# A transformer block pair with PEER and a grouped MoE: tokens turned into the banks of the MoE sums, routing on the unnormalized x, rows collected inside their own pass

## The diff under test

- The router matrix is multiplied once by the gain g4, and the router works on xT itself; the arg-max and the top two don't need the norm's factor, and the two exponentials get it as their scale. h4T, its eight scaled copies and the sums over features on TensorE are gone.
- After each chunk of the output projection, TensorE does the router's part for the chunk before it and turns that chunk of xT straight into banks 4 to 7, where the MoE outputs are then added. x3 and its copies are gone. ScalarE takes squares and the scaled rows h4 from these banks; the gain is applied when the collected rows leave PSUM (four ScalarE instructions in place of one).
- The rows of pass p are collected at the start of pass p itself.
- At the end ScalarE squares straight from the banks, the first 128 tokens from the moment their part is added, the tables for the square root are loaded ahead, and the output is scaled from PSUM and stored in four parts instead of two.

```diff
 
-            act.wait_ge(x3_ready, 1)
-            nc.scalar.activation(sq4, xT, ACT.Square).then_inc(rms_sq, 1)
-            act.wait_ge(rms_sum, 6)
-            nc.scalar.activation(rstd4, bank[7][:, 0:T], ACT.Sqrt, bias=epsc, scale=1.0 / D)\
-              .then_inc(rms_root, 1)
+            nc.scalar.activation(lam2[:, 0:1], epsc, ACT.Sqrt)
             act.dma_start(final_g, final_g_d).then_inc(small_here, 16)
 
-            act.wait_ge(route_done, 1)
-            nc.scalar.activation(route_fm, bank[4][:, 0:T], ACT.Copy).then_inc(logits_out, 1)
-            for g in range(8):
-                act.wait_ge(tokens_turned, 4 + g + 1)
-                to = h4 if g < 4 else x3
-                nc.scalar.activation(to[:, (g // 2) % 2, (g % 2) * 512:(g % 2 + 1) * 512],
-                                     bank[g % 4][:, :], ACT.Copy).then_inc(tokens_out, 1)
+            def mean_root(t):
+
+                own(nc.scalar.activation(ms_eps[:, t:t + 1], ms4[:, t, 1:2], ACT.Identity, bias=epsc, scale=1.0 / D))
+                return nc.scalar.activation(rstd4[:, t:t + 1], ms4[:, t, 0:1], ACT.Sqrt, bias=ms_eps[:, t:t + 1],
+                                            scale=1.0 / D)
+
+            for h in range(2):
+                if h == 1:
+                    act.wait_ge(route_done, 1)
+                    nc.scalar.activation(route_fm, bank[0][:, 0:T], ACT.Copy).then_inc(logits_out, 1)
+                act.wait_ge(tokens_turned, 4 + 2 * h + 2)
+                for t in range(NT):
+                    ins = nc.scalar.activation(h4[:, t, h * 512:(h + 1) * 512], bank[4 + 2 * t + h][:, :], ACT.Square,
+                                               accum_out=ms4[:, t, h:h + 1])
+            own(ins)
+            for t in range(NT):
+                ins = mean_root(t)
+            ins.then_inc(rms_root, 1)
+            act.wait_ge(h4_ready, 1)
+            for t in range(NT):
+                for h in range(2):
+                    nc.scalar.activation(h4[:, t, h * 512:(h + 1) * 512], bank[4 + 2 * t + h][:, :], ACT.Copy,
+                                         scale=rstd4[:, t:t + 1]).then_inc(tokens_out, 1)
             act.wait_ge(route_exp, 1)
-            nc.scalar.activation(gex, gex, ACT.Exp)
-            nc.scalar.activation(pw[:, :, 1:2], pw[:, :, 0:1], ACT.Exp).then_inc(route_expd, 1)
+            for t in range(NT):
+                nc.scalar.activation(gex[:, t], gex[:, t], ACT.Exp, scale=rstd4[:, t:t + 1])
+                ins = nc.scalar.activation(pw[:, t, 1:2], pw[:, t, 0:1], ACT.Exp, scale=rstd4[:, t:t + 1])
+            ins.then_inc(route_expd, 1)
 
             def rows_left(nth):
 
                 act.wait_ge(x_built, nth)
-                nc.scalar.activation(XT[:, 0:4].rearrange("p k t -> p (k t)"), bank[1][:, :],
-                                     ACT.Copy).then_inc(xt_ready, 1)
-
-            def gate_and_rows(p):
-
+                for k in range(4):
+                    ins = nc.scalar.activation(XT[:, k], bank[1][:, k * P:(k + 1) * P], ACT.Copy,
+                                               scale=small[:, SM["g4"]][:, k:k + 1])
+                ins.then_inc(xt_ready, 1)
+
+            def moe_pass(p):
+
+                rows_left(p + 1)
                 act.wait_ge(gu_done, p + 1)
                 nc.scalar.activation(sg, bank[0][:, 0:FF], ACT.Silu).then_inc(silu_ready, 1)
-                rows_left(p + 2)
...
-                nc.scalar.activation(h4[:, t], x3[:, t], ACT.Square, accum_out=ms4[:, t:t + 1])\
-                  .then_inc(act_step, 1)
-                steps[0] += 1
-                act.wait_ge(act_step, steps[0])
-                nc.scalar.activation(ms4[:, t:t + 1], ms4[:, t:t + 1], ACT.Sqrt, bias=epsc, scale=1.0 / D)\
-                  .then_inc(rms_root, 1)
+                act.wait_ge((x4_ready, comb_done)[t], n_over + GROUPS)
+                for h in range(2):
+                    ins = nc.scalar.activation(squares[:, t, h * 512:(h + 1) * 512], bank[4 + 2 * t + h][:, :],
+                                               ACT.Square, accum_out=ms4[:, t, h:h + 1])
+                own(ins)
+                mean_root(t).then_inc(rms_root, 1)
 
 
...
 
+            link(v.tensor_tensor(routeW, routeW, bc(small[:, SM["g4"]], 2, NG + NE), ALU.mult))
...
-                ins = v.tensor_tensor(x_, x_, bank[1 + n][:, :].rearrange("p (k t) -> p k t", k=2), ALU.add)
-            ins.then_inc(x3_ready, 1)
-
-            dve.wait_ge(rms_root, 6)
-            link(v.reciprocal(rstd4, rstd4))
-            for k in range(KD):
-                ins = v.scalar_tensor_tensor(h4T[:, k, :], xT[:, k, :], small[:, SM["g4"]][:, k:k + 1], rstd4,
-                                             ALU.mult, ALU.mult)
-            ins.then_inc(h4_ready, 1)
+                v.tensor_tensor(x_, x_, bank[n][:, :].rearrange("p (k t) -> p k t", k=2), ALU.add)\
+                 .then_inc(x3_ready, 1)
+
             link(v.memset(pad8, low))
             link(v.tensor_copy(before[:, 0:NE], const[:, CN["upper"]][:, 0:NE]))
             link(v.tensor_tensor(before[:, NE:], const[:, CN["upper"]][:, 0:NE], ident[:, 0:NE], ALU.subtract))
             dve.wait_ge(route_done, 2)
-            link(v.tensor_copy(logit, bank[7][:, 0:NT * (NG + NE)].rearrange("p (t e) -> p t e", t=NT)))
+            link(v.tensor_copy(logit, bank[3][:, 0:NT * (NG + NE)].rearrange("p (t e) -> p t e", t=NT)))
...
                 ins = v.max_index(gi8[:, t, :], gm8[:, t, :], pad8[:, t, :])
             link(ins)
             link(v.tensor_copy(gif, gi8))
+            dve.wait_ge(rms_root, 6)
+            v.reciprocal(rstd4, rstd4).then_inc(h4_ready, 1)
...
                 dve.wait_ge(x_built, nth)
-                v.tensor_copy(XT[:, 4:8].rearrange("p k t -> p (k t)"), bank[2][:, :]).then_inc(xt_ready, 1)
+                v.tensor_tensor(XT[:, 4:8], bank[2][:, :].rearrange("p (k t) -> p k t", k=4),
+                                bc(small[:, SM["g4"]][:, 4:8], 2, P), ALU.mult).then_inc(xt_ready, 1)
 
...
             dve.wait_ge(route_done, 5)
-            link(v.tensor_copy(slot_tags, bank[5][:, 0:2 * PASSES].rearrange("p (n a) -> p n a", a=2)))
+            link(v.tensor_copy(slot_tags, bank[3][:, 384:384 + 2 * PASSES].rearrange("p (n a) -> p n a", a=2)))
 
...
                 dve.wait_ge(silu_ready, p + 1)
                 v.tensor_tensor(hid, bank[0][:, FF:2 * FF], sg, ALU.mult).then_inc(hid_ready, 1)
 
                 if not first:
                     dve.wait_ge(comb_done, p)
                 v.tensor_copy(tag_now, tag).then_inc(pass_step, 1)
-                dve.wait_ge(pass_step, 3 * p + 5)
+                dve.wait_ge(pass_step, 3 * p + 3)
                 v.tensor_scalar(comb, count1, tag_now[:, 0:1], tag_now[:, 1:2], ALU.is_equal, ALU.mult)\
                  .then_inc(comb_ready, 1)
-                rows_right(p + 2)
                 dve.wait_ge(hid_turned, p + 1)
...
                 hidden_and_slots(i + GROUPS, slot_tags[:, bass.ds(i + GROUPS, 1)].rearrange("p n a -> p (n a)"))
 
             dve.wait_ge(comb_done, n_over + GROUPS)
+            dve.wait_ge(small_here, 32)
             for t in range(NT):
+                dve.wait_ge(rms_root, 7 + t)
+                link(v.reciprocal(rstd4[:, t:t + 1], rstd4[:, t:t + 1]))
                 for h in range(2):
                     cols = slice(h * 512, (h + 1) * 512)
-                    ins = v.tensor_tensor(x3[:, t, cols], x3[:, t, cols], bank[4 + 2 * t + h][:, :], ALU.add)
-                ins.then_inc(x4_ready, 1)
-            for t in range(NT):
-                dve.wait_ge(small_here, 32)
-                dve.wait_ge(rms_root, 7 + t)
-                link(v.reciprocal(ms4[:, t:t + 1], ms4[:, t:t + 1]))
-                v.scalar_tensor_tensor(x3[:, t], x3[:, t], ms4[:, t:t + 1], final_g,
-                                       ALU.mult, ALU.mult).then_inc(out_ready, 1)
+                    v.scalar_tensor_tensor(y_out[:, t, cols], bank[4 + 2 * t + h][:, :], rstd4[:, t:t + 1],
+                                           final_g[:, cols], ALU.mult, ALU.mult).then_inc(out_ready, 1)
...
                                                  for b in range(2) for t in range(NT)]).then_inc(mixT_done, 1)
             pe.wait_ge(mixT_out, 8)
-            project_fm(pe, C_OUT2, N_OUT, mix2T)
-
-            sums_over_features(pe, sq4, 5)
-            pe.wait_ge(h4_ready, 1)
-            for k in range(KD):
-                q = k % 2
-                ins = mm(bank[4][64 * q:64 * q + NG + NE, 0:T], routeW[:, k, :], h4T[:, k, :],
-                         start=k < 2, stop=k >= KD - 2)
-            ins.then_inc(route_done, 1)
+
+            def turn_and_route(n):
+
+                pe.wait_ge(x3_ready, n + 1)
+                for k in (2 * n, 2 * n + 1):
+                    q = k % 2
+                    ins = mm(bank[0][64 * q:64 * q + NG + NE, 0:T], routeW[:, k, :], xT[:, k, :],
+                             start=k < 2, stop=k >= KD - 2)
+                if n == N_OUT - 1:
```

(125 more changed lines are left out.)

4 lines of the change are left out of this document (1 added, 3 removed).

## What the kernel has to compute

```python
x = x + jnp.einsum('bse,ed->bsd', mix, w_out[l])
h = rmsnorm(x, ffn_norm[l]).reshape(B * S, D)
y = hierarchical_moe(h, w_group[l], w_router[l], w_gate[l], w_up[l], w_down[l])
x = x + y.reshape(B, S, D)
return rmsnorm(x, final_norm)

def rmsnorm(x, gain):
    x32 = x.astype(jnp.float32)
    y = x32 * lax.rsqrt(jnp.mean(x32 * x32, axis=-1, keepdims=True) + RMS_EPS)
    return (y * gain.astype(jnp.float32)).astype(x.dtype)

def hierarchical_moe(h, w_group, w_router, w_gate, w_up, w_down):
    group_logits = jnp.einsum('td,dg->tg', h, w_group)
    g_sel = jnp.argmax(group_logits, axis=-1)
    p_group = softmax(group_logits)[g_sel]
    in_group = jnp.einsum('td,de->te', h, w_router)[group g_sel]
    top_p, top_i = lax.top_k(jax.nn.softmax(in_group, axis=-1), 2)
    top_p = top_p / jnp.sum(top_p, axis=-1, keepdims=True)
    # y = sum over the two experts of p_group * top_p * (silu(h wg) * (h wu)) wd
```

## Where the time went without the edit

| | |
|---|---|
| time, median of 3 runs | 1500.44 us (1498.64 to 1504.49) |
| the profiled execution's own time | 1494.45 us |
| its span | 1492.6 us |
| TensorE busy, matmul | 1235.9 us (83%) |
| VectorE busy | 722.1 us (48%) |
| ScalarE busy | 384.2 us (26%) |
| GpSimd busy | 296.9 us (20%) |
| bytes moved | 459.34 MB, mean 308 GB/s |
| mean granted TensorE clock | 0.943 of full |
| chain that ended last, by engine | PE 51%, DMA 36%, DVE 6%, ACT 4% |
| chain, by line | arena<-uv_in 25%, L2195 12%, L2064 9%, wring<-moe_in 5%, L2504 5%, arena<-moe_in 4% |

### One profiled run, no edit

The page is one execution under the profiler, slowest core; times in us unless marked ns, Lnnn a source line. Parts: engine busy times, 40 slices in busy tenths (PEclk is TensorE's granted clock), DMA queues, the critical chain, the costliest instruction groups (busy, mean ns, idle before and its releaser), DMA issues.

```text
span 1492.6 us, 15970 instructions
## 1 busy us (share of the span) xinstructions
PE 1235.9 (83%) x5860; PEld 774.2 (52%) x5860; DVE 722.1 (48%) x1861; ACT 384.2 (26%) x1038; POOL 296.9 (20%) x273
## 2 busy tenths in 40 slices
PE   5999998799999778787777777789999968675776
PEld 3887877745555323243222232289997854322232
DVE  2265522676677557677777764455323133111112
ACT  2014422133233233332333332234213121000001
POOL 0000000234344334444444444100500000000000
PEclk9899999899999999989999999999998789888899
DMA  8712245589999999999999999663104246999996
GB/s 351 283 59 85 85 155 213 231 326 422 421 421 421 421 422 421 421 386 423 421 421 421 421 408 422 267 272 121 57 29 169 85 183 273 428 425 426 423 426 245
DMA packets 58536, 459.34 MB, mean 308 GB/s; under 512 B 6624, under 2 KB 6880, under 8 KB 7648
## 3 DMA queue, kind: packets, MB, share of 16 engines
q0 software_dynamic: 36864, 268.45, 43.5%
q1 hardware_dynamic: 21168, 188.55, 31.1%
q10 hardware_dynamic: 432, 1.40, 0.2%
HBM read 457.32 MB, written 1.05 MB: 307 GB/s over the span
## 4 chain that ended last, share of the span: by engine, by line
PE 51%; DMA 36%; DVE 6%; ACT 4%; issue 2%; SPq 1%; DVEq 0%; ACTq 0%
DMA arena<-uv_in,arena 25%; PE bank L2195 12%; PE bank L2064 9%; DMA wring<-moe_in 5%; PE bank L2504 5%; DMA arena<-moe_in 4%; PE bank L2286 4%; PE bank L2158 3%; DVE arena L1618 2%; PE bank L544 2%; PE bank L2283 2%; DMA wring<-stream_in 2%; PE bank L583 2%; PE bank L2133 1%; ACT arena L948 1%
## 5 line engine op out<-in xcount | busy, mean ns | idle before, releaser
L2195 PE MATMUL bank<-arena 128*128 128x512 f32 x1024 | 485.2, 618 | 118.8 <-ACT arena L952 118.7
L1618 DVE CUSTOM_DVE_ANT_0 arena<-arena 128x1024 f32<-128x1024 f32 x256 | 313.8, 1226 | 211.7 <-DMA arena<-uv_in,arena 211.3
L683 POOL DMA_INDIRECT arena<-uv_in,arena x256 | 275.3, 1075 | 673.7 <-PE bank L2195 384.8
L2195 PEld LDWEIGHTS bank<-arena 128*128 128x128 f32 x1024 | 191.1, 195 | 383.1 <-ACT arena L952 192.6
L944 ACT ACTIVATE arena<-arena 128x2 f32<-128x2 f32 x128 | 26.2, 205 | 431.5 <-DVE arena L1618 431.4
L2064 PE MATMUL bank<-wring,arena 128*128 128x256 f32 x608 | 136.0, 385 | 1.3 <-DVE arena L1216 1.3
L2064 PEld LDWEIGHTS bank<-wring,arena 128*128 128x128 f32 x608 | 116.8, 194 | 18.1 <-issue 2.1
L2504 PE MATMUL bank<-wring,arena 128*32 128x512 f32 x320 | 75.0, 687 | 31.3 <-DMA wring<-moe_in 22.6
L2504 PE MATMUL bank<-arena 128*32 128x512 f32 x224 | 75.0, 683 | 16.0 <-DMA wring<-moe_in 8.1
L952 ACT ACTIVATE arena<-const,arena 128x128 f32<-128x128 f32 x256 | 86.7, 385 | 0.0
L1932 DVE TENSOR_TENSOR arena<-bank,arena 128x256 f32<-128x256 f32 x9 | 3.8, 425 | 149.1 <-ACT arena L1146 149.0
(11 more groups left out here) (441 smaller groups left out, 1460.0 us busy)
## 6 DMA issues: line engine op xcount, KB each, us to landing
wring<-stream_in SPq DMA_DIRECT2D x67, 1024.0 KB, 9.3
wring<-moe_in SPq DMA_DIRECT2D x21, 2048.0 KB, 15.1
arena<-moe_in SPq DMA_DIRECT2D x15, 2048.0 KB, 15.8
arena<-moe_in SPq DMA_DIRECT2D x21, 1024.0 KB, 20.8
wring<-moe_in SPq DMA_DIRECT2D x15, 1024.0 KB, 19.9
arena<-uv_in,arena POOLq DMA_INDIRECT x256, 12.8
xT<-xT_in SPq DMA_DIRECT2D x1, 1024.0 KB, 5.1
arena<-ctxT_in SPq DMA_DIRECT2D x1, 1024.0 KB, 10.7
```

The lines of the kernel that those rows point to most:

```text
L683: pool.indirect_dma_start(G[:, j, :], None, uv_d, src).then_inc(gathered[j], 16)
L1618: v.tensor_tensor_reduce(out=junk, in0=G[:, j, 0:D], in1=h2[:, t, :], scale=1.0, scalar=0.0, op0=ALU.mult, op1=ALU.add, accum_out=dots[:, ...
L2195: ins = mm(bank[1 + 2 * tile + c][:, :], diag[:, j, :], G[:, j, D + c * 512:D + (c + 1) * 512], start=False, stop=False, skip_group_check= ...
```

## Timing with the edit

| | before | after |
|---|---|---|
| median of 20 runs each | 1498.35 us | 1489.42 us |
| lowest to highest | 1491.98 to 1505.93 | 1481.02 to 1500.32 |
| profiled execution, span | 1492.6 us | 1488.8 us |
| mean granted clock there | 0.943 | 0.947 |

What follows compares the result with a forecast made beforehand. It took the MoE to be bound by its weight loads. Gains of 10 us at the start, 1 to 2 in the last passes and 3.5 at the end made 15 from 1500.4: 1485.5 us, range 1479 to 1493.

Steps and rivals of the forecast that it cites:

- Main cause: MoE passes: weight loads at 423 to 428 GB/s set the pace, so earlier first expert products bring the end forward.
- The start: Output projection to first expert products: 18.8 us falls to about 4, projection grows by 5, together 10 us gained.
- The last two passes: Tail of the MoE: collecting of 3.78 us leaves one stretch, one collecting returns before the overflow pass; 1 to 2 us gained.
- leaves the stretch between gate/up and down products: Last two passes: collecting rows, 3.78 us, no longer stands between these products; part of the 1 to 2 us gain.
- The end: After the last addition, 11.7 us: addition and table load go, half the squares and part of the store overlap; 3.5 us gained.
- part of the store overlap: Output store at the end: part of it runs beside other work, counted within the 3.5 us gain.
- The rival: Within passes: collecting makes the chain exceed loads of 29 to 30 us; seven passes lose 3 us each, 1507; slower 0.03.

## Looking back

### Why the prediction had the mechanism right and counted too large a gain

The forecast was 1485.5 us, 15 us less than before, in 1479 to 1493; measured were 1489.42 us and a gain of 9.9 us by the ratio (6.6 to 13.2).

**Main cause, right.** The forecast said that the MoE runs at the speed of its weights, so the end follows the first expert products. That is what made the kernel faster: the norm, the sums and the transposes are off the way between the output projection and the first expert pass, so the gate/up products of pass 1 were done 10.8 us earlier, counted from the start of the projection, and pass 1 to pass 8 took 204.4 us before and 204.5 after. With useless matmuls put ahead of the first pass of the changed kernel, its gate/up products were done 10.2 us later, those of pass 8 11.65 us later, and the kernel measured 1.0046 (1.0028 to 1.0065) of the kernel before: the whole gain went away. The Trainium skill's page "DMA: Bandwidth & Descriptors", section "Where 436 GB/s comes from", puts the ceiling of the DMA fabric at about 435 GB/s and says that for transfers between HBM and on-chip memory the HBM side binds, at about 358. The trace of this one core shows 422 to 429 GB/s in the full slices of the MoE, nearly all of it read from HBM: it stays under the first figure and goes over the second, and the measurement decides.

**The start, 10 us forecast, 10.8 measured, but with errors on both sides, so that the agreement is in part luck.** The router's part and the transposes of one chunk were put at 1.6 us, with three such steps inside the projection; they took 1.15 us each and two of them lie inside, so the projection grew by 2.3 us, not by 5. Behind it the logits took 2.8 us, not the 4 forecast. The logits were there 33.0 us after the projection's start instead of 46.7, 13.7 us earlier, not 10. From the logits to the first expert product it then took 16.4 us instead of 13.5, where the forecast had no change. 2.3 us of these 2.9 are the collecting of rows at 6.15 us instead of 3.82, at a granted clock of 0.60 on average, a mix of its two levels (1.2 and 2.4 GHz), instead of 1.00. TensorE had stood idle for 4.7 us, and then the clock was at 0.50, the lower level, through the rank products. This pair overstates the difference: in two other profiles each, with the same routing ahead, collecting took 5.4 us in the kernel before and 5.8 and 6.0 us in the changed one. The Trainium skill's page "TensorE: Matmul & The Clock Gate", section "HAM oscillation — how this bites in real kernels", warns of such gaps between groups of matmuls; the trace agrees as to the fall behind the idle stretch. With TensorE's waits filled with useless matmuls, collecting took 3.8 us at a granted clock of 1.00, but the kernel measured 0.9948 (0.9931 to 0.9964) of before, no better than the 0.9934 (0.9912 to 0.9956) of the change, so the price in time is not shown.

**The last two passes, 1 to 2 us gained forecast, 2.7 lost.** The step that failed is the sentence that the collecting "leaves the stretch between gate/up and down products" with a gain left over. Its 3.8 us did leave, but the down weights of pass 8 land only after the gate/up products (the load stands in the chain ahead of the down products), and TensorE, almost idle until then, ran those products in 5.37 us at a granted clock of 0.68, where before they took 3.69 at 1.00. So the stretch took 9.3 us instead of 8.5. Without these 1.7 us it would have been 0.9 us shorter than before, so in this pair the lower clock, which the forecast had no term for, is what turned a gain here into a loss. With the new order of the rows alone, on the kernel before, the products took 3.68 us at 1.00, and the stretch 7.2 us. Behind it, the collecting and its copies came back ahead of the overflow pass, 22.2 us instead of 20.3. That order alone measured 1.0001 (0.9980 to 1.0021): no gain or loss that the runs resolve.

**The end, 3.5 us gained forecast, 0.9 lost.** This is the larger mistake. The computing from the last down products to the last scaling did shrink by 3.4 us. The forecast added "part of the store overlap" and took the store's time as it was. Instead, from the last scaling to the end took 8.9 us instead of 4.6. Both kernels load 6 MB of weights for a second overflow pass that this data doesn't have, 4 MB of them after the last down products; because the computing is quicker, the stores now meet them. With these loads left out, the changed kernel's stores landed in 2.1 us instead of 8.3, 2.5 us after the last scaling instead of 8.9, and it measured 1484.57 us, 0.9889 (0.9859 to 0.9919) of before. The kernel before gained only 1.6 us in its trace by the same edit, and 0.9984 (0.9957 to 1.0011) in its times. Two stores of 512 KB in place of four of 256 KB were as slow, 9.0 us, so it is not the size. The Trainium skill's page "DMA: Bandwidth & Descriptors", section "Issuing engines are not separate DMA queues", says that transfers started by ScalarE, SyncE or GpSimd all run on the same 16 DMA engines and interleave there. The runs agree in so far as the stores slow down beside the loads, but here SyncE issued both. A store issued from ScalarE instead of SyncE would by that rule still share the engines with the loads; no run here tried it.

**The rival, a pass whose chain gets longer than its loads,** did not come: 204.5 us against 204.4 for the seven passes.

The terms as measured: +2.3 (projection), -13.05 (routing and pass 1), +0.1 (passes), +2.7 (pass 8's down products and the overflow pass), +0.9 (the end) give -7.0 us in the two profiled executions. The difference between this and the 9.9 us of the times lies within their interval (6.6 to 13.2).

### What to carry to other kernels

Where loads saturate the memory for hundreds of microseconds, look for what starts the stream and what stands behind it; here, moving the collecting of rows within the stream cost and earned nothing that could be resolved. Before counting a shorter tail as gained, list the DMA traffic still under way when the last store is issued, above all prefetches for a turn that may not come: the sooner the store, the more of them it meets. A loop whose range may be empty should be looked up in the trace, since here its body ran once with nothing to do.

### What was not expected of the hardware

- The same 256 KB store took 2.1 us alone and 8.3 us behind 4 MB of loads issued in the 6 us before it; without these loads the end of the span came 2.5 us after the last computing.
- The granted clock differs at the same place between executions. The output projection's first two chunks took 14.08 us at a granted clock of 1.00 in the profile of the change, and 15.89 us at 0.88 in the one with the loads left out, with nothing different ahead of them. Over the 20 runs of the changed kernel a higher mean clock goes with a shorter time: the run with the mean clock of 0.953 took 1481.25 us, the two with 0.936 took 1498.68 and 1500.32. Differences of 2 or 3 us between two kernels can only be read stage by stage in traces like these, and there from more than one execution, not in medians of a few runs.
